# A norm's sum of squares moved from VectorE to GpSimd at two attention entries, with two weight low parts moved behind the rotation

**Profile.** How to read it: one execution, slowest core, us unless ns; L and a number is a source line. 1 busy time by engine, 2 the same in 40 slices (tenths; PEclk the granted TensorE clock), 3 DMA queues, 4 the chain that set the end, 5 groups by cost and what they waited for, 6 DMA issues and landing times. The chain is left out here.

```text
span 2263.8 us, 40295 instructions
## 1 busy us (share of the span) xinstructions
PE 2141.9 (95%) x14761; PEld 1874.6 (83%) x14761; DVE 1463.0 (65%) x3068; ACT 1021.5 (45%) x1893; POOL 79.1 (3%) x101
## 2 busy tenths in 40 slices
PE   6999999999999799988999999989999889999998
PEld 4777777777767688878999999977777789999886
DVE  6677877547775677775666653369566765666632
ACT  3555554435553466664443332324455544434322
POOL 1000000000000011100000000112100000000000
PEclk9999999999999999999999999988999999999999
DMA  5533331253112222222233243401111213333331
GB/s 128 136 103 107 97 84 51 84 111 66 38 38 65 57 76 75 70 71 57 86 91 93 83 116 90 93 19 41 50 40 44 67 46 94 93 90 89 108 90 50
DMA packets 354765, 174.69 MB, mean 77 GB/s; under 512 B 61055, under 2 KB 350696, under 8 KB 354664
## 3 DMA queue, kind: packets, MB, share of 16 engines
q1 hardware_dynamic: 351976, 168.19, 27.1%
q0 software_dynamic: 2688, 5.20, 1.0%
HBM read 166.58 MB, written 2.16 MB: 75 GB/s over the span
## 5 line engine op out<-in xcount | busy, mean ns | idle before, releaser
L307 PE MATMUL ps<-h_parts,parts 128*128 128x264 f32 (+3 forms) x8576 | 1306.9, 310 | 28.1 <-PEq L1352 12.3
L307 PEld LDWEIGHTS ps<-h_parts,parts 128*128 128x128 f32 x8576 | 1171.2, 190 | 121.2 <-issue 32.2
L266 ACT ACTIVATE parts<-ring 128x1024 fp32r<-128x1024 f32 (+1 forms) x284 | 309.2, 1092 | 653.3 <-PE ps L307 455.3
L282 DVE TENSOR_TENSOR parts<-ring,parts 128x1024 fp32r<-128x1024 f32 (+1 forms) x268 | 339.1, 1268 | 167.9 <-ACT parts L266 166.9
L307 PE MATMUL ps<-wide_parts,parts 128*128 128x512 f32 (+1 forms) x720 | 246.2, 342 | 0.0
L307 PE MATMUL ps<-up_hidden,parts 128*128 128x264 f32 (+1 forms) x1056 | 241.4, 322 | 1.7 <-PEq L2781 1.7
L307 PEld LDWEIGHTS ps<-up_hidden,parts 128*128 128x128 f32 x1056 | 175.1, 188 | 17.4 <-issue 2.1
L2764 DVE TENSOR_TENSOR up_u<-ps,norm_rstd 128x264 f32<-128x264 f32 (+2 forms) x176 | 74.7, 425 | 163.8 <-PE ps L307 153.4
L307 PEld LDWEIGHTS ps<-wide_parts,parts 128*128 128x128 f32 x720 | 136.3, 189 | 16.4
L307 PE MATMUL ps<-gated_high,parts 128*128 128x512 f32 x256 | 82.8, 405 | 2.9 <-DVE wide_parts L1249 2.9
L3094 DVE TENSOR_TENSOR res<-ps,res 128x264 f32<-128x264 f32 (+2 forms) x72 | 31.4, 455 | 82.8 <-PE ps L307 69.3
(11 more groups left out here) (327 smaller groups left out, 2521.9 us busy)
## 6 DMA issues: line engine op xcount, KB each, us to landing
ring<-in_ffn_w_up SPq DMA_DIRECT2D x88, 512.0 KB, 3.8
ring<-in_ssm_w_in SPq DMA_DIRECT2D x48, 512.0 KB, 4.0
ring<-in_ffn_w_down SPq DMA_DIRECT2D x32, 704.0 KB, 4.5
ring<-in_da_w_qkv SPq DMA_DIRECT2D x24, 512.0 KB, 3.9
ring<-in_dsa_w_in SPq DMA_DIRECT2D x24, 512.0 KB, 3.7
ring<-in_att_w_in SPq DMA_DIRECT2D x40, 256.0 KB, 3.7
ssm_prefix<-prefix_rows SPq DMA_DIRECT2D x32, 256.0 KB, 4.1
ring<-in_ssm_w_out SPq DMA_DIRECT2D x16, 512.0 KB, 3.8
```

The source lines that it names most:

```text
L266: self.nc.scalar.activation(self.part(st, u, 0), self.slot(x, st.kt), ACT.Copy).then_inc(self.w_high, 1)
L282: self.nc.vector.tensor_tensor(self.part(st, u, 1), self.slot(u % st.ring, st.kt), self.part(st, u, 0).bitcast(F32), ALU.subtract).then_in ...
L307: m = self.nc.tensor.matmul(out, w[:, n], b, start=start and f == j == 0, stop=stop and f == st.kt - 1 and j == 2)
```

**Old kernel.**

- median of 3 runs: 2262.82 us (2262.06 to 2267.11)
- profiled execution, its own time: 2265.59 us
- its span, first to last instruction: 2263.8 us
- mean granted TensorE clock: 0.977
- TensorE busy: 2141.9 us, 95%
- VectorE busy: 1463.0 us, 65%
- ScalarE busy: 1021.5 us, 45%
- GpSimd busy: 79.1 us, 3%

**Computes.**

```python
def rmsnorm(x, w):
    y = x * lax.rsqrt(jnp.mean(x * x, axis=-1, keepdims=True) + EPS)
    return y * w
...
x = x + rmsnorm(y, post_norm[i])       # end of one layer
h = rmsnorm(x, pre_norm[i + 1])        # entry of the next
q, k, v = split(h @ w_qkv)             # then rope on q and k
```

**Change tried.** In both entries, GpSimd makes the sum of the first seven squares (`pool_sum`): its first add takes tiles 0 and 1, without zeroing, then tiles 2 to 6 one by one, each when its square is there and the add before is done. The eighth square is not added at all: TensorE multiplies it by ones as a second product into the same bank. Its waits are for six adds and for all eight squares. VectorE's zeroing and adds are gone. In `pairs`, GpSimd's adds stand ahead of its DMAs, and the low parts of units (1, 0) and (1, 1) stand in VectorE's step 0: the first behind the rotation, ahead of the first mask; the second behind the first masks, ahead of the wait for the exponentials. The number of `accumulated` signals of an entry goes from 9 to 6.

```diff
@@ -622,7 +622,7 @@
         c["rstd_steps"] += 4
         c["post_steps"] += 2 * KT
         c["squared"] += KT
-        c["accumulated"] += 1 + KT
+        c["accumulated"] += KT - 2
         c["tokens"] += 2
         self.spread = Spread(k, KT, None, lambda f: k.h_parts[:, f, 0:T], lambda f: k.h_parts[:, KT + f, 0:T])
 
@@ -642,8 +642,14 @@
                     m.then_inc(done, 1)
 
     def pe_sum(self, pe):
-        pe.wait_ge(self.k.nsem["accumulated"], self.base["accumulated"] + 1 + KT)
-        self.sum_over_partitions(self.T, 6, self.k.acc)
+
+        k = self.k
+        pe.wait_ge(k.nsem["accumulated"], self.base["accumulated"] + KT - 2)
+        pe.wait_ge(k.nsem["squared"], self.base["squared"] + KT)
+        for b, (c, w) in enumerate(halves(self.T)):
+            k.nc.tensor.matmul(k.ps[:, 6 + b, 0:w], k.ones, k.acc[:, c:c + w], start=True, stop=False)
+            m = k.nc.tensor.matmul(k.ps[:, 6 + b, 0:w], k.ones, self.squares(KT - 1)[:, c:c + w], start=False, stop=True)
+        m.then_inc(k.nsem["summed"], 1)
 
     def pe_tokens(self, pe):
 
@@ -697,14 +703,15 @@
                 weights()
         self.low(dve, KT - 1)
 
-    def dve_sum(self, dve):
+    def pool_sum(self, pool):
+
         k, n, at = self.k, self.k.nsem, self.base
-        k.nc.vector.memset(k.acc[:, 0:self.T], 0.0).then_inc(n["accumulated"], 1)
-        dve.wait_ge(n["accumulated"], at["accumulated"] + 1)
-        for f in range(KT):
-            dve.wait_ge(n["squared"], at["squared"] + f + 1)
-            k.nc.vector.tensor_tensor(k.acc[:, 0:self.T], k.acc[:, 0:self.T], self.squares(f), ALU.add).then_inc(n["accumulated"], 1)
-            dve.wait_ge(n["accumulated"], at["accumulated"] + f + 2)
+        total = k.acc[:, 0:self.T]
+        for f in range(1, KT - 1):
+            pool.wait_ge(n["squared"], at["squared"] + f + 1)
+            if f > 1:
+                pool.wait_ge(n["accumulated"], at["accumulated"] + f - 1)
+            k.nc.gpsimd.tensor_tensor(total, total if f > 1 else self.squares(0), self.squares(f), ALU.add).then_inc(n["accumulated"], 1)
 
     def tables(self, dve, cos, sin, from_cos, from_sin):
 
@@ -1666,6 +1673,10 @@
             def _(sp):
                 k.stream(sp, st, nxt)
 
+            @block.gpsimd
+            def _(pool):
+                pre.pool_sum(pool)
+
             @block.tensor
             def _(pe):
                 def linear(chunk):
@@ -1921,7 +1932,6 @@
                         out(s)
                 pre.dve(dve, lambda: k.low_on_vector(dve, st, (0, 2)))
                 k.low_on_vector(dve, st, (0, 3))
-                pre.dve_sum(dve)
                 k.low_on_vector(dve, st, (0, 4))
                 k.low_on_vector(dve, st, (0, 5))
                 pre.tables(dve, k.cos1[:], k.sin1[:], k.cos1[:], k.sin1[:])
@@ -2411,6 +2422,8 @@
                         dve.wait_ge(sem["rope"], 2 * s + q + 1)
                     if not diff:
                         k.low_on_vector(dve, st, st.after(s, 1, st.depth))
+                    if diff and isinstance(s, int) and s == 0:
+                        k.low_on_vector(dve, st, (1, 0))
                     for n, (c, nq) in enumerate(TILES):
                         N = c + nq
                         for z in taken(s, n):
@@ -2426,6 +2439,8 @@
                                                    accum_out=mx[0:nq, x:x + 1]).then_inc(sem["masked"], 1)
                             dve.wait_ge(sem["masked"], 10 * s + 2 * n + j + 1)
                             v.tensor_scalar(nm[0:nq, x:x + 1], mx[0:nq, x:x + 1], -0.125, None, ALU.mult).then_inc(sem["nm"], 1)
+                        if diff and isinstance(s, int) and s == n == 0:
+                            k.low_on_vector(dve, st, (1, 1))
                         if diff and n == 1:
                             k.low_on_vector(dve, st, st.after(s, 2, st.depth))
                         if diff and n >= 3:
@@ -2465,9 +2480,6 @@
                 if diff:
                     pre.dve(dve, lambda: None)
                     k.low_on_vector(dve, st, (0, 2))
-                    k.low_on_vector(dve, st, (1, 0))
-                    pre.dve_sum(dve)
-                    k.low_on_vector(dve, st, (1, 1))
                     pre.tables(dve, cos, sin, k.cos2, k.sin2)
                 step(0, norm=False)
                 step(1, norm=False)
```

**Estimate beforehand.** TensorE, busy for 95% of the span, was taken as the bound, so only its waits and added work count. Terms 5.6 + 0.9 + 3.1 = +9.6 us on the median 2262.8 gave 2272.4 us, range 2262.5 to 2278.

**Outcome.** About level: a run takes 0.48% more time than it did.

The changed kernel takes 2275.45 us (median of 6 runs, 2270.85 to 2276.79), the kernel before, run beside it, 2263.36: a ratio of 1.0048, with a 95% interval from 1.0035 to 1.0061. By the ratio that is 10.9 us slower (7.9 to 13.8); the two medians lie 12.1 apart, inside the same interval. The profiled execution has a span of 2275.0 us where the one before had 2263.8.

The account below looks back on a forecast made before the run.

Parts of the forecast that it names:

- Each add then costs VectorE 1.36 - 0.14 = 1.22: Both entries: a GpSimd add of 1.36 us holds VectorE up by 1.22 us; six cost 7.3 us.
- L691, L693 or L682 once per tile at about 1.9, tile period 3.3: Both entries: one of VectorE's three per-tile instructions takes about 1.9 instead of 0.7, tile period 3.3 instead of 2.05.
- +5.6; the missing 1.7 is the lead that VectorE had: Sliding-window entry: TensorE's tile products end at 529.4 instead of 523.77, 5.6 us later; VectorE's lead absorbs 1.7.
- The second product ... +0.9: Sliding-window entry: the second product over partitions is pure added TensorE work, 0.9 us.
- the fifth half-product ends at 772.05 + 6.7: Differential attention's entry: stretched tiles end TensorE's fifth half-product at 778.75 instead of 772.05; the 4.24 us wait goes.
- +3.1: Differential attention's entry: the product over partitions ends at 780.9 instead of 777.84, 3.1 us later.
- Low parts covered: Differential attention: moved low part (1,0) covered by 0.4 us, (1,1) hidden in the exponentials' wait; zero, 0.3 if cover short.
- the clock falls too: Differential attention's entry: TensorE's clock also falls in the stretched tiles, about +3 us on the forecast, 2275.5; chance 0.14.
- The ports don't collide: Both entries: VectorE keeps its pace beside GpSimd's adds; +0.9 and -3.7, together -2.8 us, 2260; chance 0.14.
- GpSimd starves: Both entries: VectorE's chain keeps the ports, GpSimd's adds run only after it; about +1 us, 2264; chance 0.12.

**Why the prediction was right.**

It gave +9.6 us and a time of 2272.4; the difference measured is +10.9 (7.9 to 13.8), and the absolute time, 2275.45, lies in the range. The mechanism, GpSimd's adds holding VectorE up, is seen in the trace hold by hold. The run that takes away that one thing is the one with the same adds behind the chain instead of beside it (-9.7, from 1.0048 to 1.0005). Two more agree, and each changes two things: the adds on VectorE, another engine and another place (-15.4 against the changed kernel), and fills in place of adds, no reading and less time (-16.8). A second set of adds made it worse by 10. By its steps:

- **"Each add then costs VectorE 1.36 - 0.14 = 1.22".** The add takes 1.29 alone and 1.49 to 1.86 beside VectorE, but it holds VectorE for only 1.04: of its 1.84 at 508.04, 0.69 passes while L699 still has the ports, and the held instruction ends 0.55 after the add and not a whole 0.74. Six make 6.2, not 7.3.
- **"L691, L693 or L682 once per tile at about 1.9, tile period 3.3".** The sizes were about right, the pattern was not: two holds in every other tile, never L699 (the old L693), since the adds ask when that one starts. VectorE's period alternates between 4.12 and 2.05, and the low parts come every 3.1.
- **"+5.6; the missing 1.7 is the lead that VectorE had".** Measured 6.0 (the tiles end at 530.38 instead of 523.77, and the entry began 0.63 later), by two errors that nearly cancel: the holds are 1.1 less in all, but the last two low parts come 0.8 apart now as before, so TensorE has two tiles left and not one (530.38 - 526.74 = 3.64, and not 2.2). The lead is not used up.
- **"The second product ... +0.9".** 0.86 at the first entry.
- **Second entry, "the fifth half-product ends at 772.05 + 6.7".** The tiles cost 6.4. The four products by ones took 1.59 and not 2.1: each row of two records starts 0.44 or 0.45 behind the last, and the earlier trace rows gave 1.05 for four by a modelled end. Hence +2.05 behind the sum, where +3.1 was forecast, and +1.84 at the first scores. Of the 1.1 too much, 0.3 are the tiles and 0.5 the products; the rest is within what modelled ends leave open.
- **Low parts covered.** No wait for them appears at 796.06. What I had not worked out is what their old place cost: 2.30 us for (1,0) and its wait, and the clock behind them. The run with only this edit is some 4 us faster than the kernel before (0.17%). The change has this gain inside its +3.2 at the second entry: against it GpSimd's sum costs 6.6 (1.0012 less 0.9983), or 5.6 by the next scores (48.16 and 42.52).
- **Clock.** The rival "the clock falls too" was refuted in its place, the stretched tiles, and right that the clock belongs in the sum. The forecast took its falls as unchanged. In the trace, two falls of before (behind the waits of 4.24 and 3.05) became one longer one behind the wait of 3.42, +1.3, and one new one stands at 1026, +1.3. Without these two the trace stands at 6.8 + 1.8 = +8.6, 1.0 under the forecast. The first of them goes with the longer wait ahead of the scores and belongs to the change at least in part; the second does not, as seven other traces lack it and one has it in which GpSimd adds nothing. So the total of +9.6 fits because terms that were 1 us too large stand beside a fall of the clock that was not forecast: the direction and the mechanism were worked out, the closeness of the figure is in part luck.
- **"The ports don't collide"** and **"GpSimd starves"** are both refuted: VectorE never keeps GpSimd out for longer than the instruction that it has begun.

The late adds took 2265.51, near the 2264 given for "starves": it is the same order of work, reached by a wait. But that 2264 had no term for what the moved low parts gain.

**What to carry to other kernels.**

An engine that is idle is not free if its instructions hold up the engine whose work is on the path: an add that takes VectorE 0.72 (one eighth of 5.77) holds it for 1.04 when GpSimd makes it beside VectorE's chain. Ask first where the old work stood: at the first entry it was hidden, and could only be made worse. And take a change with several parts apart: here the small part, two instructions moved behind the work on which TensorE waits, was worth some 4 us, and the large part, the adds on GpSimd beside the chain, lost 15 against the same adds on VectorE behind it. Some 10 of these were the overlap. The other 6 remained with late adds on GpSimd; that their length (1.3 instead of 0.7 each) is the reason is argued from the wait of 2.93 ahead of the product by ones, and shown by no run.

**What the runs showed of the hardware.**

- **GpSimd arriving second.** It waits for the VectorE instruction under way (the add from 508.04 takes 1.84 instead of 1.29, L699 keeps its 0.69) and then goes ahead of VectorE's next one (L688 takes 1.78 instead of 0.74), although VectorE issues back to back. By the Trainium skill (SBUF — State Buffer, "Who interferes with whom") the one that issues first has the shared ports for its whole instruction and the other blocks; the trace agrees in both orders, but for 0.14 to 0.19 us at the seam in which both run. What the trace adds is the price: 1.04 us of VectorE for each 512-column add, less than the add's own 1.29.
- **A write doesn't take part.** At the first entry six fills of 0.53 ran beside L705, which reads two tiles; neither waited for the other (L705 kept its 0.69). By the same page a GpSimd instruction that only writes does not contend; the fills agree.
- **The clock's fall has a chance in it.** Behind one pause (2.95 to 2.98 idle behind eight records of scores; 1012.80 to 1016.10 in the kernel before) the clock fell in four of eleven traces, with the same instructions around it. Behind another, of 2.64 or 2.65 ahead of the first entry's tiles, it fell in six of eleven. Five of these kernels have the entry as in the kernel before: in three the 72 products took 16.89 to 16.94 and in two 18.23 and 18.48 (granted clock 0.59 and 0.50 from 507 to 510 instead of 1.00). With the late adds they took 18.46 and with the six adds on VectorE 19.77. In the changed kernel TensorE waits for VectorE in this stretch anyway, and such a fall (granted clock 0.52 from 507 to 510) costs it nothing. So in one profile a difference of 1 to 3 us can be the clock's alone. Counting from an entry's own start does not take that out; a term of this size is read safely only with the granted clock of its stretch beside it.
